# Bank assignment and order of operations at the stage edges of a macaron encoder layer

**Profile.** One profiled execution on the slowest core, in us unless ns is written; L12 is line 12 of the kernel. 1 busy time (PEld: TensorE's weight loads), 2 busy tenths in 40 slices (PEclk: granted clock), 3 DMA queues, 4 the chain that ended last, 5 costly groups with the idle time before them and its releaser, 6 DMA issues.

```text
span 2850.1 us, 49572 instructions; the slowest of 8 cores (2842.9 to 2850.1 us)
## 1 busy us (share of the span) xinstructions
PE 2814.3 (99%) x14332; PEld 1268.4 (45%) x14332; DVE 1572.0 (55%) x2561; ACT 1329.6 (47%) x2129; POOL 550.5 (19%) x507
## 2 busy tenths in 40 slices
PE   7999999999999999999999999999999999999999
PEld 3444454444444444444445444444444444444444
DVE  3346646653566656665663545566565355547455
ACT  2122366643766553443346665254335667434234
POOL 0022100332032331420020032151011123231003
PEclk9999999999999999999999999999999999999999
DMA  9973733364285666344442112534443211225443
GB/s 206 245 163 104 182 94 110 118 146 130 60 208 143 168 163 190 132 144 133 149 133 82 60 60 67 193 118 135 147 141 103 75 60 60 68 81 178 137 141 115
DMA packets 101485, 366.57 MB, mean 129 GB/s; under 512 B 11760, under 2 KB 11760, under 8 KB 100976
## 3 DMA queue, kind: packets, MB, share of 16 engines
q1 hardware_dynamic: 79360, 284.22, 30.0%
q0 software_dynamic: 21872, 79.18, 14.3%
HBM read 325.61 MB, written 91.75 MB: 146 GB/s over the span
## 4 chain that ended last, share of the span: by engine, by line
PE 88%; ACT 6%; issue 3%; DVE 1%; DMA 1%; POOL 1%; ACTq 0%; SPq 0%; DVEq 0%; POOLq 0%
PE ps L886 23%; PE ps L916 19%; PE ps L1091 7%; PE ps L1114 4%; PE ps L1099 3%; PE ps L1133 3%; PE ps L970 3%; PE ps L977 2%; PE ps L982 2%; PE ps L958 2%; PE ps L951 2%; PE ps L965 2%; PE ps L1033 2%; PE ps L944 2%; PE ps L904 2%
## 5 line engine op out<-in xcount | busy, mean ns | idle before, releaser
L886 PE MATMUL ps<-sb_xn,sb_ring 128*128 128x512 bf16 x3008 | 680.1, 381 | 5.9 <-DMA sb_ring<-w 5.5
L916 PE MATMUL ps<-sb_act,sb_ring 128*128 128x512 bf16 x2532 | 564.7, 379 | 0.0
L886 PEld LDWEIGHTS ps<-sb_xn,sb_ring 128*128 128x128 bf16 x3008 | 283.2, 98 | 360.0 <-issue 40.1
L1601 DVE SCALAR_TENSOR_TENSOR sb_h<-ps,sb_h 128x512 f32<-128x512 f32 x384 | 261.2, 689 | 262.3 <-PE ps L916 261.5
L916 PEld LDWEIGHTS ps<-sb_act,sb_ring 128*128 128x128 bf16 x2532 | 242.0, 98 | 295.2 <-issue 11.2
L709 POOL TENSOR_TENSOR sb_rstd<-sb_rstd,sb_P 128x512 f32<-128x512 f32 x144 | 189.6, 1327 | 623.7 <-ACT sb_P L1188 621.4
L1379 ACT ACTIVATE sb_P<-ps 128x1024 bf16<-128x1024 f32 (+1 forms) x208 | 207.2, 996 | 215.4 <-PE ps L1033 211.9
L1091 PE MATMUL ps<-sb_xn,sb_ring 128*128 128x512 bf16 x1024 | 231.5, 379 | 0.9 <-ACT sb_th L1429 0.9
L1007 PE MATMUL ps<-sb_xn,sb_ring 128*128 128x512 bf16 x832 | 195.9, 379 | 0.0
L1443 DVE SCALAR_TENSOR_TENSOR sb_xn<-sb_h,sb_gains,sb_rstd 128x512 bf16<-128x512 f32 x228 | 171.0, 776 | 28.5 <-ACT sb_rstd L1209 28.5
L1682 DVE SCALAR_TENSOR_TENSOR sb_tt<-sb_th,ps 128x512 f32<-128x512 f32 x128 | 87.5, 687 | 157.5 <-PE ps L1099 140.5
(11 more groups left out here) (122 smaller groups left out, 3932.6 us busy)
## 6 DMA issues: line engine op xcount, KB each, us to landing
sb_ring<-wb SPq DMA_DIRECT2D x379, 512.0 KB, 3.8
wb<-sb_ring SPq DMA_DIRECT2D x143, 512.0 KB, 5.1
sb_ring<-w POOLq DMA_DIRECT2D x99, 512.0 KB, 7.8
out<-sb_h POOLq DMA_DIRECT2D x24, 512.0 KB, 3.8
sb_h<-x SPq DMA_DIRECT2D x16, 512.0 KB, 11.1
sb_h<-x POOLq DMA_DIRECT2D x16, 512.0 KB, 6.7
out<-sb_h POOLq DMA_DIRECT2D x16, 256.0 KB, 2.7
sb_ring<-p POOLq DMA_DIRECT2D x4, 512.0 KB, 5.2
```

Source lines behind the costliest of these rows:

```text
L886: mm = pe.matmul(b, lhsT=r[:, e, k, :], rhs=xn[n % 2][:, k, slab(s)], start=(k == 0), stop=(k == 7))
L916: mm = pe.matmul(b, lhsT=r[:, m % 2, c, :], rhs=act_b[:, 2 * c + s, :], start=(c == 0), stop=(c == nch - 1), skip_group_check=(d < ahead))
L1601: dve.scalar_tensor_tensor(out=h[n % 2][:, m, slab(s)], in0=ps[banks[d % len(banks)]], scalar=0.25 if plain else 0.5, in1=h[n % 2][:, m, s ...
```

**Old kernel.**

| | before |
|---|---|
| time, median of 3 runs (lowest to highest) | 3170.65 us (2850.11 to 3319.12) |
| profiled execution: its time / span of the slowest core | 2851.18 us / 2850.1 us |
| spans of the eight cores | 2842.9 to 2850.1 us |
| TensorE busy, matmuls | 2814.3 us (99%), 14332 |
| VectorE busy | 1572.0 us (55%) |
| ScalarE busy | 1329.6 us (47%) |
| GpSimd busy | 550.5 us (19%) |
| chain that ended last: TensorE, ScalarE, issue | 88%, 6%, 3% |

**Reference program.**

```python
h = x
h = h + 0.5 * swiglu_ffn(rms_norm(h, ffn1_norm), ffn1_w_gu, ffn1_w_down)    # D_FF 2816
u = rms_norm(h, mix_norm)
qa, ka, va, qb, kb, vb = split(u @ w_in)          # per-head rms_norm on q and k
ya = chunk_band_attention(qa, ka, va, 8, a_bias, None)
yb = chunk_band_attention(qb, kb, vb, 2, b_alibi, b_sinks)
ga, gb = split(sigmoid(u @ w_gate))
h = h + (ga * (ya @ w_proj_a) + gb * (yb @ w_proj_b)) @ w_out
h = h + 0.5 * swiglu_ffn(rms_norm(h, ffn2_norm), ffn2_w_gu, ffn2_w_down)
h = h + sigmoid(rms_norm(h, ple_norm) @ w_ple_gate) * (p @ w_ple_proj)
```

**Modification.** Banks, orders and engines of some operations change; what is computed stays. The embedding gate uses four pairs of banks in all passes but the last. The value products take the banks (6,7), (2,3), (0,1) in turn. The first set of the banks of a second FFN's seven-product thirds is the other one. In those thirds the second copy stands ahead of the silu for every chunk, and the first down product's early matmuls are issued inside the gate products, ahead of the last chunk's P4. ScalarE's four norm operations in `project` are spread over four steps. VectorE makes three of the last norm's columns that GpSimd and ScalarE made, and GpSimd makes two of the four differences for the last FFN. Some of VectorE's norm columns are shared out over other steps.

```diff
--- before.py
+++ after.py
@@ -84,7 +84,7 @@
 
 LAST_SUMS = {4: (0, 1), 5: (2,), 6: (3, 4), 7: (5,), 8: (6,), 9: (7,), 13: (8,), 14: (9, 10), 15: (11, 12)}
 
-ASIDE = {(2, 0): range(10, 16), (3, 0): range(10, 16), (3, 2): range(8, 16), (3, 3): range(8, 16)}
+ASIDE = {(2, 0): range(10, 16), (3, 0): range(10, 16), (3, 2): range(8, 16), (3, 3): range(8, 13)}
 
 EARLY = {(1, 0, 2): (1, 1), (0, 1, 2): (0, 3), (1, 1, 2): (1, 3), (2, 1, 2): (2, 3)}
 
@@ -158,7 +158,7 @@
 def wino_set(n, w, T, g):
 
     i = WINO_THIRDS.index((n, w, T))
-    first = 1
+    first = 1 - w
     while T > 0:
         i -= 1
         T -= 1
@@ -170,6 +170,16 @@
 
     base, j = 3 * wino_set(n, w, T, g), g // 2
     return base + (j + 1) % 3, base + (j + 2) % 3, base + j % 3
+
+
+def ple_pair(n, oc):
+
+    return oc % (4 if n < NPASS - 1 else 3)
+
+
+def v_bank(t, hf):
+
+    return (6, 2, 0)[t % 3] + hf
 
 
 def gate_bank(i):
@@ -498,6 +508,7 @@
     s_xa = sem("xa")
     s_made = sem("made")
     s_T = sem("T")
+    s_Tp = sem("Tp")
     s_wp = sem("wp")
     s_c1 = sem("c1")
     s_c2 = sem("c2")
@@ -719,6 +730,20 @@
             pool.tensor_tensor(out=hrs[i % 2][:, :], in0=h[n % 2][:, k, slab(s)], in1=rstd[s][:, :],
                                op=ALU.mult).then_inc(s_xp, 1)
 
+        def pool_T(n, w, j):
+
+            x = xn[n % 2]
+            pool.wait_ge(s_xa, xa_until(n, 2 * w, 16))
+            if j == 0:
+                pool.wait_ge(s_xn, xn_until(n, 2 * w, 0, 4))
+                pool.wait_ge(s_m3, (n + w) * 64)
+                pool.tensor_tensor(out=T_all[:, 0], in0=x[:, 0:4, slab(1)], in1=x[:, 0:4, slab(0)],
+                                   op=ALU.subtract).then_inc(s_Tp, 1)
+            else:
+                pool.wait_ge(s_m3, (n + w) * 64)
+                pool.tensor_tensor(out=T_all[:, 2], in0=x[:, 4:8, slab(1)], in1=x[:, 0:4, slab(1)],
+                                   op=ALU.subtract).then_inc(s_Tp, 1)
+
         def row_sums(f):
 
             x = FILLS[f]
@@ -815,6 +840,9 @@
                 ahead(n, "pg", 3)
                 for j in ASIDE[job]:
                     by_rstd(job[0], job[1], j)
+                if job[1] == 2:
+                    pool_T(job[0], 1, 2)
+                    pool_T(job[0], 1, 0)
             for oc, (k, s) in enumerate(ple_order(n)):
                 ahead(n, "pg", k // 2)
                 pool_wait = n * 16 + oc + 1
@@ -872,8 +900,22 @@
             nch = c1 - c0
             q = ffn_at(n, w)
             beat = first_beat(n, w, T) if att is not None else 0
+            banks = down_banks(n, w, T)
+
+            def begin_down(d):
+
+                m, s = down_order(n, w, T)[d]
+                r = unit(n, "dn", w, T, m // 2)[:, 0:2 * nch * 128].rearrange(
+                    "p (a c n) -> p a c n", a=2, c=nch)
+                b = take(banks[d], s_hd, hd_at(n, w, T, m, s))
+                for c in range(nch - 1):
+                    if m == 0:
+                        pe.wait_ge(s_act, group_at(n, w, c0 + c, s))
+                    pe.matmul(b, lhsT=r[:, m % 2, c, :], rhs=act_b[:, 2 * c + s, :],
+                              start=(c == 0), stop=False, skip_group_check=True)
+
             if (n, w, T) in WINO:
-                wino(n, w, T)
+                wino(n, w, T, begin_down)
             for g, (c, s) in enumerate(gu_order(n, w, T) if (n, w, T) not in WINO else ()):
                 r = unit(n, "gu", w, c)[:, :].rearrange("p (a k n) -> p a k n", a=2, k=8)
                 i = plain_before(n, w, T) + g
@@ -892,17 +934,9 @@
                     if job == (0, 0) and g == 0 and e == 0:
                         for j in range(8, 16):
                             bare_sum(0, 0, j)
-            banks = down_banks(n, w, T)
             ahead = 4 if (n, w, T) in WINO else 0
-            for d, (m, s) in enumerate(down_order(n, w, T)[:ahead]):
-                r = unit(n, "dn", w, T, m // 2)[:, 0:2 * nch * 128].rearrange(
-                    "p (a c n) -> p a c n", a=2, c=nch)
-                b = take(banks[d], s_hd, hd_at(n, w, T, m, s))
-                for c in range(nch - 1):
-                    if m == 0:
-                        pe.wait_ge(s_act, group_at(n, w, c0 + c, s))
-                    pe.matmul(b, lhsT=r[:, m % 2, c, :], rhs=act_b[:, 2 * c + s, :],
-                              start=(c == 0), stop=False, skip_group_check=True)
+            for d in range(1, ahead):
+                begin_down(d)
             for d, (m, s) in enumerate(down_order(n, w, T)):
                 r = unit(n, "dn", w, T, m // 2)[:, 0:2 * nch * 128].rearrange(
                     "p (a c n) -> p a c n", a=2, c=nch)
@@ -925,7 +959,7 @@
                     for j in LAST_SUMS.get(d, ()):
                         bare_sum(job[0], job[1], j)
 
-        def wino(n, w, T):
+        def wino(n, w, T, begin_down):
 
             c0, first = THIRDS[T][0], wino_groups_before(n, w, T)
             x, t = xn[n % 2], WINO_FFNS.index((n, w)) * 4
@@ -936,6 +970,9 @@
                     own = unit(n, "s", w, c0 + g)[:, :].rearrange("p (a k n) -> p a k n", a=4, k=4)
                 kb, ka, kd = wino_banks(n, w, T, g)
                 fresh = T == 0 and g < 2
+                T_split = (n, w) == (NPASS - 1, 1)
+                if p == P4 and g == nch_of(T) - 1:
+                    begin_down(0)
                 if p == P1:
                     b = take(kb, s_l1, i + 1)
                     for k in range(4):
@@ -953,13 +990,15 @@
                 if p == P6:
                     pe.wait_ge(s_c1, i + 1)
                     if fresh:
-                        pe.wait_ge(s_T, t + 2)
+                        pe.wait_ge(s_T, t + (1 if T_split else 2))
                     for k in range(4):
                         mm = pe.matmul(ps[kb], lhsT=own[:, 0, k, :], rhs=T_all[:, 1, k, :], start=False,
                                        stop=False, skip_group_check=True)
                 if p == P7:
                     b = take(kd, s_u0, i + 1)
-                    if fresh:
+                    if fresh and T_split:
+                        pe.wait_ge(s_Tp, 1)
+                    elif fresh:
                         pe.wait_ge(s_T, t + 3)
                     for k in range(4):
                         mm = pe.matmul(b, lhsT=own[:, 1, k, :], rhs=T_all[:, 2, k, :], start=(k == 0),
@@ -972,7 +1011,7 @@
                 if p == P4:
                     pe.wait_ge(s_c3, i + 1)
                     if fresh:
-                        pe.wait_ge(s_T, t + 4)
+                        pe.wait_ge(s_T, t + (2 if T_split else 4))
                     for k in range(4):
                         mm = pe.matmul(ps[kd], lhsT=raw[:, 1, 4 + k, :], rhs=T_all[:, 3, k, :], start=False,
                                        stop=(k == 3), skip_group_check=True)
@@ -1014,7 +1053,7 @@
             rv = [unit(n, "v", j)[:, 0:1920].rearrange("p (k n) -> p k n", k=3) for j in range(3)]
             for t in range(8):
                 for hf in range(2):
-                    b = take((2 + 2 * t + hf) % 4, s_vD if hf else s_vA, n * 8 + t + 1)
+                    b = take(v_bank(t, hf), s_vD if hf else s_vA, n * 8 + t + 1)
                     for k in range(8):
                         mm = pe.matmul(b[:, 0:320], lhsT=xn[n % 2][:, k, t * 128:(t + 1) * 128],
                                        rhs=rv[k // 3][:, k % 3, hf * 320:(hf + 1) * 320],
@@ -1123,7 +1162,7 @@
             for oc, (m, s) in enumerate(ple_order(n)):
                 a = n * 16 + oc
                 r = unit(n, "pg", m // 2)[:, :].rearrange("p (a k n) -> p a k n", a=2, k=8)
-                b = take(2 * (oc % 3), s_pth, a + 1)
+                b = take(2 * ple_pair(n, oc), s_pth, a + 1)
                 for k in range(8):
                     if m == 0:
                         if 8 * s + k in ASIDE.get((n, 3), ()):
@@ -1133,7 +1172,7 @@
                     mm = pe.matmul(b, lhsT=r[:, m % 2, k, :], rhs=xn[n % 2][:, k, slab(s)],
                                    start=(k == 0), stop=(k == 7))
                 mm.then_inc(s_pl, 1)
-                b = take(2 * (oc % 3) + 1, s_plt, a + 1)
+                b = take(2 * ple_pair(n, oc) + 1, s_plt, a + 1)
                 for k in range(2):
                     mm = pe.matmul(b, lhsT=re_[:, k, m * 128:(m + 1) * 128], rhs=rt[:, k, slab(s)],
                                    start=(k == 0), stop=(k == 1))
@@ -1266,15 +1305,11 @@
                     act.activation(out=c1[s], in_=ps[wino_banks(n, w, T, g)[0]],
                                    func=AF.Copy).then_inc(s_c1, 1)
                 if p == P6:
-                    if g > 0:
-                        act.wait_ge(s_g0, i + 1)
-                        act.activation(out=c1[s], in_=c1[s], func=AF.Silu).then_inc(s_l0, 1)
                     act.wait_ge(s_wp, product_at(n, w, T, g, P6))
                     act.activation(out=c2[s], in_=ps[wino_banks(n, w, T, g)[0]],
                                    func=AF.Copy).then_inc(s_c2, 1)
```

(37 more changed lines are left out.)

**Forecast.** TensorE was taken to bound the kernel, busy 2814.3 of 2850.1 us. Gains of 3.3 + 1.7 + 0.8 + 1.1 = 6.9 us, plus one for hidden waits, less one for moved waits, gave 2844 us from 2851.18, range 2834 to 2856.

**Effect.** Run time stayed within half a per cent, down by 0.27%.

| | before | after |
|---|---|---|
| all executions: median (lowest to highest) | 2927.3 us (2849.67 to 3377.48), 11 | 2842.38 us (2841.39 to 3344.4), 11 |
| undisturbed executions: median (lowest to highest) | 2850.36 us (2849.67 to 2850.93), 5 | 2842.27 us (2841.39 to 2844.81), 8 |
| profiled execution, span of the slowest core | 2850.1 us | 2840.4 us |
| VectorE busy | 1572.0 us | 1573.9 us |
| ScalarE busy | 1329.6 us | 1318.9 us |

In some executions of either kernel the cores of a die run at a lower granted clock, which alone makes times of 2927 to 3377 us; they are left out of the second row and of the ratio. The ratio of after to before is 0.9973, with a 95% interval of 0.9964 to 0.9983: 8.1 us faster by the medians of the second row, within 2%.

What follows compares the result with a forecast made beforehand.

Steps and rivals of the forecast that it cites:

- the change stays inside 2%: Whole kernel: time within 2% of before, chance 0.98; faster by over 2% 0.01, slower by over 2% 0.01.
- The GpSimd sums: Embedding gate: two sums of 2048 columns on GpSimd, estimated 5 us each, 10 us together, off TensorE's path.
- The start of the last FFN: Last FFN's first groups: waits of 1.8 and 1.5 us on banks the embedding gate holds should go, 3.3 us.
- The value products: Value products: their waits on the last key tiles, 1.7 us in five places, should go with the new bank order.
- The copy ahead of silu: Products at L970: the copy ahead of silu serves their waits of 1.2 us, of which 0.8 was counted.
- The ScalarE-made columns at the edge of the last embedding gate: Edge of the embedding gate: waits on two ScalarE-made columns, 1.1 us, should go, as VectorE makes the last three.
- One more microsecond for hidden waits: Waits under about 0.17 us, hidden under modelled product ends: one us more estimated, one taken back for waits that move.
- The strongest way to the other side: Last FFN's third product waits for late GpSimd sums, transfers slip: 10 us lost, 4 gained, 2857 us; no separate chance.

**Why the prediction's sum came near while its terms were wrong.**

**The size of the whole.** 7.2 us were forecast (2851.18 to 2844) and 8.1 measured (ratio 0.9973, 0.9964 to 0.9983). The forecast that the change stays inside 2% held, and so did its ground: TensorE was busy 99% of the time and the change removes none of its products. But the sum came near by errors that cancel, which is luck. The main cause of the gain is that visible waits at stage edges and many hidden ones went, 12.2 us in all; on the way into the last FFN 3.8 to 5.1 us were given back, and 2.4 to 3.8 us of that is the price of the two sums on GpSimd. With only these two sums put back on VectorE the kernel took 2838.7 us in place of 2842.3 (2.4 us less when each is set against the kernel before beside it), and on the four cores compared that stretch lost 2.4 to 3.8 us less.

**The GpSimd sums, said to lie off TensorE's path: the main step that failed.** Their length was estimated at 5 us each and measured 4.06 and 4.49. What was missed is what they do to VectorE. Its operations with two operands in SBUF took 4.27 and 4.53 us beside them, in place of 0.69 and 0.75, and ended 0.5 us behind the sums. By this VectorE loses 7.4 us and is spared two sums of 1.22 us each, so 5.0 us net, and its last add of the gate came 5.1 us later. It had no room: in the same gate before it was busy 9.69 of 10 us. TensorE waited 5.8 us on it, and then ran 13 products at 1.2 GHz, 2.7 us more. Adding nothing but the two sums to the kernel before gave the same 4.27 and 4.53 us and slowed cores 4 to 7 by about 6 us (its other cores lost more at a lower granted clock, and why is open). That is the mechanism by which offloading work to a less busy engine lost time here.

The trace of the kernel before had the sign. GpSimd's float32 operations for the norm columns already held VectorE in the same gate: on core 5 the operation that makes a norm column took 1.75 us beside them and 0.74 us otherwise.

```profile
2557.69 6.64 POOL L719 TENSOR_TENSOR sb_hrs<-sb_h,sb_rstd 128x512 f32<-128x512 f32 x4 [0.45 <-ACT sb_xn L1195]
...
2559.78 1.75 DVE L1443 SCALAR_TENSOR_TENSOR sb_xn<-sb_h,sb_gains,sb_rstd 128x512 bf16<-128x512 f32 x1
```

The Trainium skill, page "SBUF — State Buffer", section "Who interferes with whom", states the rule: a VectorE instruction with two SBUF inputs and a GpSimd instruction that reads SBUF share an interface, and the one that issues first has it for its whole instruction. The rows agree: GpSimd issued first, at 2561.00 against 2561.33 us, and VectorE took 4.27 us where it otherwise takes 0.69. They agree in the unit too: with the sums cut into pieces of 512 columns the longest held operation took 1.64 us, and the one that reads one operand from PSUM kept its 0.67 us beside a piece. The Trainium skill, page "GPSIMD Engine Reference", section "4.1 Engine selection", puts a two-input elementwise operation at about twice VectorE's time; here it was 4.06 and 4.49 us against 1.22, over three times, and the measurement decides.

**The start of the last FFN, 3.3 us from free banks.** This failed as well. The two waits on banks were named rightly, but behind them stood a second one: the third group of products needs ScalarE's first copy, and ScalarE makes it only when VectorE's last add of the gate is done. New banks don't move that add. With only the bank moves made in the kernel before, TensorE entered the FFN sooner and waited 3.2 us one step later; that stretch cost 0.5 us more than before on core 5 and 1.7 to 2.2 us on three others, part of it slow products after the longer wait. A wait that a profile names is the one that ended last, not the only one there.

**The value products, 1.7 us.** Right in mechanism, short in size: 3.00 us, and the same with only the bank moves made in the kernel before. The five visible waits had hidden ones beside them.

**The copy ahead of silu, 0.8 us.** Short in size: the four places where the products waited for that copy gave 1.84 us. That the new order gives it is read from the place; the order was not run alone.

**The ScalarE-made columns at the edge of the last embedding gate, 1.1 us.** Wrong: nothing was gained. Before, the eighth product of the second slab waited 1.15 us; after, the fifth waits 1.16. The last column that GpSimd and ScalarE make is needed three products earlier, and it isn't ready much earlier: on core 5 ScalarE's eight column operations started over 11.0 us before, and the five over 9.2 us after, as it does one for each step of the gate, behind a tanh that waits for VectorE.

**One more microsecond for hidden waits.** The largest error of size. The down product inside the gates gave 2.64 us (11 x 0.24), VectorE's columns ahead of two gates 1.90 (1.4 us of such waits, the line below, stood in the list of the kernel before and was left out of the sum), the mixes behind gates 1.24, the first set of banks 0.83, ScalarE's norm 0.75: 7.4 us together.

```profile
PE ps L1133 <- DVE sb_xn L1443: 1.4, 5, 0.3
```

**The strongest way to the other side** had GpSimd's sums come late for the products that use them. They were done before those products (at 2569.5 us on core 5, where the third group of the FFN's products starts at 2586.85); the harm went through VectorE instead, and with 12.2 us gained elsewhere the kernel didn't turn slower.

**What to carry to other kernels.**

Before work goes to an idle engine, look at what its neighbour does in the same microseconds: here a GpSimd operation of 4.06 us over SBUF held VectorE's operation with two SBUF operands for its whole length, and as VectorE set the end of the stage the move cost more than it spared. An operation of unequal length in the trace before (0.74 and 1.75 us) is the sign to look for. Where one engine is 99% busy and matmul ends are modelled, the list of waits shows only part of what stage edges cost; compare the start of the same instruction in two traces. When a wait is about to be removed, find what the next instruction needs: here the same engine supplied that too, and nothing was gained.

**What the runs showed of the hardware.**

- Cutting GpSimd's sums into four pieces each let VectorE in between, and its end of the gate moved from 51.72 to 49.13 us, but the sums took 12.1 us in place of 8.5, and the kernel's time stayed (2843.2 against 2842.3 us).
- VectorE's operations with two operands in SBUF took 4.27 and 4.53 us beside GpSimd sums of 4.06 and 4.49 us, in place of 0.69 and 0.75, on cores 1, 5 and 7 alike and in both kernels that have the sums whole.
- A TensorE wait of 5.8 us was followed by a granted clock of 0.50 for 13 products, a further 2.7 us. Where three waits of 0.8 us stood in the same gate the clock stayed at 1.00. At the start of the last FFN waits of 0.9 and 3.2 us, with four products between, were followed by a mean granted clock of 0.54 over 5.0 us (bank moves alone) and 0.60 over 4.3 us (changed kernel with its sums on VectorE).
